# Attention with plain float32 values and probabilities, transposed memory kept in SBUF, and the last head's exponentials issued earlier

### Which function is being tuned?

```python
# 8 heads, two softmax maps per head, S = 1024 keys, 128 queries per core
q, k, v = columns of rmsnorm(x) @ w_in                 # q,k: (S, 8, 2, 64); v: (S, 8, 128)
s = q @ k.T * 64 ** -0.5 + rel_bias[bucket]            # per head and map, masked block-causally
p = softmax(s)
a = p[map 0] - lam * p[map 1]
o = rmsnorm(a @ v) * (1 - lambda_init)                 # per head, all float32
y_b = o @ w_b_proj                                     # branch B
y_a = multiscale_pool(xn @ w_in[:, :1024]) @ w_a_proj  # branch A
h = x + (g_a * y_a + g_b * y_b) @ w_out
ckv = rmsnorm(mem) @ w_ckv                             # mem: 256 rows; its keys are ck, its values cv
h = h + cross_attention(rmsnorm(h) @ w_cq, ckv) @ w_co
h = h + relu(rmsnorm(h) @ w_ff1) ** 2 @ w_ff2
```

### What does the change do?

Values and transposed probabilities are kept as plain float32, without a low part. An attend is now 8 plain float32 matmuls of 128 columns, and ScalarE's copy out of PSUM frees the bank. The transposed memory is written where it stays, in the half of the value buffer that fell free, and its store and its reload are gone. In the last head ScalarE no longer rounds weights ahead of its two exponentials, and VectorE takes fewer low parts between the two score steps.

```diff
-        VS = at("values_hi_lo", [P, 2 * ST, 2 * P], 64 * KB, F32R)
+        VS = at("values", [P, 2 * ST, P], 64 * KB)
-        ATH = at("probs_t_hi", [P, ST, P], 96 * KB, F32R)
-        ATL = at("probs_t_lo", [P, ST, P], 100 * KB, F32R)
+        AT = at("probs_t", [P, ST, P], 96 * KB)
-        MT = at("mem_t", [P, KT, MEM], 32 * KB)
+        MT = at("mem_t", [P, KT, MEM], 72 * KB)
...
# sync engine
-            for i in range(4):
-                sp.wait_ge(*in_sbuf("mem", i))
-            sp.dma_start(mem_scratch, MTS[:].rearrange("p k m -> p (k m)")).then_inc(mem_stored, 16)
...
-                    load_units(loaded, loaded + 2)
-                    loaded += 2
+                    load_units(loaded, loaded + 4)
+                    loaded += 4
                     sp.wait_ge(tensor_done, DONE["k", h, 0, 1])
-                    sp.dma_start(MT[:].rearrange("p k m -> p (k m)"), mem_scratch).then_inc(mem_t_loaded, 16)
-                    load_units(loaded, loaded + 2)
-                    loaded += 2
...
# tensor engine, attend
-                    v = VS[:, 2 * i + h % 2, :]
-                    mm(acc[:, 0:2 * P], ATH[:, i, :], v, start=(i == 0), stop=False)
-                    ins = mm(acc[:, 0:2 * P], ATL[:, i, :], v, start=False, stop=(i == ST - 1))
+                    ins = mm(acc[:, 0:P], AT[:, i, :], VS[:, 2 * i + h % 2, :], start=(i == 0), stop=(i == ST - 1))
...
# scalar engine
+            def probs_out(h, i):
+                finished("probs", h, i)
+                signal_free(A(AT[:, 4 * i:4 * i + 4, :], tiles(PS[BANK["probs", h, i][0]]), ACT.Copy), "probs", h, i)
...
-            act.wait_ge(bias_stored, 16)
             for i in range(4):
                 finished("mem", i)
-                    ins = A(MTS[:, k, :], PS[bank][:, n * MEM:(n + 1) * MEM], ACT.Copy,
+                    ins = A(MT[:, k, :], PS[bank][:, n * MEM:(n + 1) * MEM], ACT.Copy,
...
-            act.wait_ge(mem_t_loaded, 16)
+            for i in range(4):
+                act.wait_ge(*in_sbuf("mem", i))
+            act.wait_ge(tensor_done, DONE["k", HEADS - 1, 0, 1])
...
             h = HEADS - 1
             for m in range(2):
-                high_for("scores", h, m)
                 exp(h, m)
...
# vector engine
-            def bias_scores(h, m):
+            def bias_scores(h, m, ahead=None):
...
-                split_for("scores", h, m)
+                split_for("scores", h, m, ahead=ahead)
...
-            def probs_low(h):
+            def probs_splits(h):
                 for i in range(2):
-                    ks = slice(4 * i, 4 * i + 4)
-                    columns_low(ATH[:, ks, :], ATL[:, ks, :], "probs", h, i)
+                    split_for("probs", h, i)
...
-                signal_free(V.tensor_reduce(O[:, h, :], bank_of("attend", h)[:, 0:2 * P].rearrange(
-                    "p (l e) -> p e l", l=2), AX.X, ALU.add), "attend", h)
+                signal_free(V.tensor_scalar(O[:, h, :], bank_of("attend", h)[:, 0:P], 1.0, None, ALU.mult), "attend", h)
...
-            bias_scores(h, 0)
+            bias_scores(h, 0, ahead=0)
+            bias_scores(h, 1, ahead=0)
             split_for("ck", 0, 1, ahead=0)
-            bias_scores(h, 1)
```

More of the change, by code:

```diff
@@ L198, in v_job @@
     def v_job(pair, j):
-        _place(("v", pair, j), 2 + j % 2 if pair == 0 else j % 2, high=True)
+        _place(("v", pair, j), 2 + j % 2 if pair == 0 else j % 2)
         _step("v", pair, j, units=[FIRST[("v", pair)], FIRST[("v", pair)] + 1])
@@ L259, in _schedule @@
         for i in range(2):
-            _transposes("probs", h, i)
+            _transposes("probs", h, i, high=False)
         if last:
@@ L537, in build @@
         assert 4 * (BL + HEADS) + 4 * BL <= 12 * KB
-        MTS = at("mem_t_staged", [P, KT, MEM], shared)
         PB = at("pooled_staged", [P, 2, KT // 2 * P], shared + 8 * KB)
@@ L543, in build @@
         pooled_scratch = nc.dram_tensor("pooled_scratch", (P, GROUPS * KT * P), F32, kind="Internal").ap()
-        mem_scratch = nc.dram_tensor("mem_scratch", (P, KT * MEM), F32, kind="Internal").ap()
         banks = [ctx.enter_context(nc.psum_tensor(f"bank{b}", [P, HALF], F32)) for b in range(4)]
@@ L581, in build @@
         mem_loaded = sem("mem_loaded")
-        mem_stored = sem("mem_stored")
-        mem_t_loaded = sem("mem_t_loaded")
         mem_hi = sem("mem_hi")
@@ L732, in _ @@
             store_pooled(7)
-            for i in range(4):
-                sp.wait_ge(*in_sbuf("mem", i))
-            sp.dma_start(mem_scratch, MTS[:].rearrange("p k m -> p (k m)")).then_inc(mem_stored, 16)
-            sp.wait_ge(mem_stored, 16)
+            sp.wait_ge(bias_stored, 16)
             sp.dma_start(GATE[:], t["b_gate"][0].partition_broadcast(P)).then_inc(gate_bias_loaded, 16)
@@ L1284, in k_high, with signal_free, v_out @@
                 signal_high(A(KS[DH:P, 1, r], PS[half][DH:P, :], ACT.Copy), "k", h, half)
-            def v_high(pair, lo=0, hi=4):
+            def signal_free(ins, *what):
+                ins.then_inc(bank_free[BANK[what][0]], 1)
+            def v_out(pair, lo=0, hi=4):
                 for j in range(lo, hi):
@@ L1291, in v_high @@
                         n = 2 * j + i
-                        ins = A(VS[:, 2 * n:2 * n + 2, 0:P], tiles(PS[BANK["v", pair, j][0]])[:, 2 * i:2 * i + 2, :],
+                        ins = A(VS[:, 2 * n:2 * n + 2, :], tiles(PS[BANK["v", pair, j][0]])[:, 2 * i:2 * i + 2, :],
                                 ACT.Copy, scale=RS[:, C_X + n:C_X + n + 1])
-                    signal_high(ins, "v", pair, j)
+                    signal_free(ins, "v", pair, j)
             def exp(h, m):
@@ L1336, in _ @@
             x_roots(0)
-            v_high(0, 0, 1)
-            v_high(0, 1, 2)
+            v_out(0, 0, 1)
+            v_out(0, 1, 2)
             rstd_row(0)
@@ L1348, in _ @@
                 square(("mem", i), MN[:, i, :], MSQ[:], SS[:, C_MEM + i:C_MEM + i + 1])
-            v_high(0, 2, 3)
+            v_out(0, 2, 3)
             rstd_row(1)
@@ L1356, in _ @@
             k_high(0, 1)
-            v_high(0, 3, 4)
-            act.wait_ge(bias_stored, 16)
+            v_out(0, 3, 4)
             for i in range(4):
@@ L1391, in _ @@
                 for i in range(2):
-                    columns_high(ATH[:, 4 * i:4 * i + 4, :], "probs", h, i)
+                    probs_out(h, i)
                 k_high(h + 1, 1)
@@ L1397, in _ @@
                 if h in (1, 3, 5):
-                    v_high((h + 1) // 2)
-            act.wait_ge(mem_t_loaded, 16)
+                    v_out((h + 1) // 2)
+            for i in range(4):
+                act.wait_ge(*in_sbuf("mem", i))
+            act.wait_ge(tensor_done, DONE["k", HEADS - 1, 0, 1])
             for i in range(2):
@@ L1473, in _, with cv_out @@
             columns_high(AH[0][:, 0:4, :], "cq cols", 0)
-            def cv_high(i):
+            def cv_out(i):
                 finished("cv", i, 3)
@@ L1480, in _ @@
             columns_high(AH[0][:, 4:8, :], "cq cols", 1)
-            cv_high(0)
+            cv_out(0)
             for i in range(2):
@@ L1494, in _ @@
                 if i:
-                    cv_high(1)
+                    cv_out(1)
                 finished("cross out", i)
@@ L1670, in k_low, with v_splits @@
                                             ALU.subtract), "k", h, half)
-            def v_low(pair, lo=0, hi=4):
+            def v_splits(pair, lo=0, hi=4):
                 for j in range(lo, hi):
                     split_for("v", pair, j, ahead=None if pair else 0)
[L1675 to L1684, removed]
-            def bias_scores(h, m):
+            def bias_scores(h, m, ahead=None):
                 split_for("scores", h, m, ahead=0)
@@ L1740, in _ @@
             x_norm(0)
-            v_low(0, 0, 1)
+            v_splits(0, 0, 1)
             dve.wait_ge(rows_loaded, 16)
@@ L1750, in _ @@
             dve.wait_ge(bias_stored, 16)
-            v_low(0, 1, 2)
+            v_splits(0, 1, 2)
             k_scale(0, 0, ahead=0)
@@ L1761, in _ @@
             pool_group(3)
-            v_low(0, 2, 3)
+            v_splits(0, 2, 3)
             k_low(0, 1, ahead=0)
@@ L1767, in _ @@
             split_for("q", 0, 3, ahead=2)
-            v_low(0, 3, 4)
+            v_splits(0, 3, 4)
             def q_low(i):
@@ L1800, in _ @@
                 k_low(h + 1, 0)
-                probs_low(h)
+                probs_splits(h)
                 if h % 2 or h == HEADS - 2:
@@ L1819, in _ @@
                 if h % 2:
-                    v_low((h + 1) // 2)
+                    v_splits((h + 1) // 2)
                 if h == HEADS - 2:
@@ L1914, in _, with cv_splits @@
             columns_low(AH[0][:, 0:4, :], AL[0][:, 0:4, :], "cq cols", 0)
-            def cv_low(i):
+            def cv_splits(i):
                 split_for("cv", i, 3)
@@ L1924, in _ @@
             columns_low(AH[0][:, 4:8, :], AL[0][:, 4:8, :], "cq cols", 1)
-            cv_low(0)
+            cv_splits(0)
             for i in range(2):
```

(2 more changed lines are left out.)

### What did one profiled run look like?

One profiled execution on the slowest core, in us unless ns is written; L12 is line 12 of the kernel. 1 busy time (PEld: TensorE's weight loads), 2 busy tenths in 40 slices (PEclk: granted clock), 3 DMA queues, 4 the chain that ended last, 5 costly groups with the idle time before them and its releaser, 6 DMA issues.

```text
span 558.3 us, 7331 instructions; the slowest of 8 cores (540.6 to 558.3 us)
## 1 busy us (share of the span) xinstructions
PE 504.1 (90%) x2802; PEld 429.6 (77%) x2802; DVE 395.5 (71%) x494; ACT 288.4 (52%) x437; POOL 112.9 (20%) x77
## 2 busy tenths in 40 slices
PE   0989958999999999999997679999999898999995
PEld 0678945889988898889986679788888776887774
DVE  0879899777177814774277676999877488987785
ACT  1863624333133212331233689857786578987673
POOL 0599665152032401431121000000000000000000
PEclk9979989999999999999998798999999999999998
DMA  7945174672051601370079988997995599999981
GB/s 180 287 117 204 61 235 140 228 223 96 1 147 31 201 0 32 121 206 22 2 137 329 278 261 215 334 327 195 302 350 212 150 336 297 302 312 309 306 319 42
DMA packets 65666, 109.50 MB, mean 196 GB/s; under 512 B 3368, under 2 KB 25128, under 8 KB 65120
## 3 DMA queue, kind: packets, MB, share of 16 engines
q1 hardware_dynamic: 65488, 108.96, 63.8%
q10 hardware_dynamic: 144, 0.09, 0.1%
HBM read 105.32 MB, written 3.71 MB: 195 GB/s over the span
## 4 chain that ended last, share of the span: by engine, by line
PE 49%; DVE 20%; DMA 12%; ACT 8%; issue 7%; POOL 3%; SPq 0%; DVEq 0%; ACTq 0%; POOLq 0%
PE bank L857 14%; PE bank L859 14%; PE bank L858 14%; DVE w_lo L1557 10%; DMA w_raw<-in_w_ff 5%; ACT w_hi L1233 2%; DMA w_raw<-in_w_cq 2%; DMA x_t<-in_x_keys_t 2%; PE transpose_banks L882 2%; DMA w_raw<-in_w_ckv 2%; POOL x_rstd L813 1%; POOL w_hi L780 1%; ACT x_t_hi L1257 1%; DVE keys_hi_lo L1669 1%; DVE bank L1621 1%
## 5 line engine op out<-in xcount | busy, mean ns | idle before, releaser
L1557 DVE TENSOR_TENSOR w_lo<-w_raw,w_hi 128x1024 fp32r<-128x1024 f32 x170 | 211.9, 1284 | 36.1 <-POOL w_hi L780 18.4
L1233 ACT ACTIVATE w_hi<-w_raw 128x1024 fp32r<-128x1024 f32 x128 | 129.9, 1054 | 35.3 <-DMA w_raw<-in_w_ff 12.7
L780 POOL TENSOR_SCALAR w_hi<-w_raw 128x1024 fp32r<-128x1024 f32 x42 | 54.2, 1297 | 120.3 <-PE bank L859 78.1
L857 PE MATMUL bank<-w_hi,x_t_hi 128*128 128x256 f32 x256 | 74.6, 291 | 2.0 <-DVE w_lo L1557 2.0
L858 PE MATMUL bank<-w_lo,x_t_hi 128*128 128x256 f32 x256 | 73.5, 287 | 0.0
L859 PE MATMUL bank<-w_hi,x_t_lo 128*128 128x256 f32 x256 | 73.4, 287 | 0.0
L857 PEld LDWEIGHTS bank<-w_hi,x_t_hi 128*128 128x128 f32 x256 | 50.2, 196 | 3.2 <-DVE w_lo L1557 2.8
L857 PE MATMUL bank<-x_t_hi,w_hi 128*128 128x512 f32 x128 | 52.0, 406 | 0.4 <-DVE w_lo L1557 0.3
L859 PE MATMUL bank<-x_t_hi,w_lo 128*128 128x512 f32 x128 | 50.7, 396 | 0.0
L857 PE MATMUL bank<-w_hi,act_t_hi 128*128 128x512 f32 (+1 forms) x120 | 47.6, 397 | 3.4 <-DVE act_t_lo L1871 1.9
L858 PE MATMUL bank<-x_t_lo,w_hi 128*128 128x512 f32 x128 | 50.6, 395 | 0.0
(11 more groups left out here) (220 smaller groups left out, 1090.5 us busy)
## 6 DMA issues: line engine op xcount, KB each, us to landing
w_raw<-in_w_ff SPq DMA_DIRECT2D x64, 512.0 KB, 13.9
w_raw<-in_w_in SPq DMA_DIRECT2D x32, 512.0 KB, 7.8
w_raw<-in_w_gate SPq DMA_DIRECT2D x16, 512.0 KB, 7.3
w_raw<-in_w_ckv SPq DMA_DIRECT2D x16, 512.0 KB, 14.5
x_t<-in_x_keys_t SPq DMA_DIRECT2D x8, 512.0 KB, 12.0
bias_tile<-row_scratch SPq DMA_DIRECT2D x8, 512.0 KB, 5.4
w_raw<-in_w_b_proj SPq DMA_DIRECT2D x8, 512.0 KB, 7.7
w_raw<-in_w_a_proj SPq DMA_DIRECT2D x8, 512.0 KB, 11.8
```

What stands on the lines that cost most here:

```text
L780: nc.gpsimd.tensor_scalar(WH[slot][:], WR[RAW[u][0]][:], 1.0, 1.0, ALU.mult, ALU.mult).then_inc(w_hi, 1)
L857: mm(acc, ah, bh, start=start, stop=False)
L1233: A(WH[slot][:], WR[RAW[high][0]][:], ACT.Copy).then_inc(w_hi_act, 1)
L1557: V.tensor_tensor(WL[slot][:], WR[RAW[split][0]][:], WH[slot][:].bitcast(F32), ALU.subtract).then_inc(w_lo, 1)
```

### How fast was the old version?

| item | us |
|---|---|
| median of three runs | 560.76 (557.78 to 562.71) |
| the profiled execution's own time | 560.48 |
| span of its slowest core, which the profile shows | 558.3 |
| spans of the eight cores | 540.6 to 558.3 |
| TensorE matmul busy | 504.1 (90%) |
| VectorE busy | 395.5 (71%) |
| ScalarE busy | 288.4 (52%) |
| one low part of probabilities on VectorE (16 of them) | 0.681 |
| one low part of values on VectorE (32 of them) | 0.476 |
| reload of the transposed memory, 1024 KB, issue to landing | 14.0 |
| first attend matmul of one head to the first matmul after it | 288.29 to 290.20 |

### Faster or slower?

The kernel now needs 0.53% less time.

The changed kernel takes 557.76 us (median of 18 runs, 554.85 to 561.06) against 560.82 us: a ratio of 0.9947, with a 95% interval of 0.9929 to 0.9964. That is about 3 us faster, where 7 were forecast.

The account below looks back on a forecast made before the run. The prediction took TensorE as the limit in the heads and saw the gain in the last head, where TensorE idles and the DMA is nearly full. 4 + 2 + 1 us made 7 us, giving 553.5 us, range 545 to 560.5.

Parts of the forecast that it names:

- 4 us for the transposes: Last head: second exponential put ahead of roundings that wait for weights removes most of the transposes' 4.8 us wait; 4 us.
- 2 us for the DMA: Last head: the 1024 KB reload gone frees about 3 us of DMA, so weights land earlier; 2 us counted.
- 1 us for VectorE and the clock: Heads: VectorE loses low parts, about 26 us, but TensorE hardly waited for them; 1 us counted, clock included.
- The attend comes out even: Attend of each head: 8 plain float32 matmuls take about as much as the 16 before, 1.9 us.
- the rival of a slow plain float32 matmul: Attend: matmuls 592 ns apart, 4.7 us a head, 22 us over eight, end near 575 us; slower by over 1%: 0.07.

### Why was the prediction wrong?

The forecast was 7 us: 4 for the last head's transposes, which would no longer wait for probabilities once both exponentials went ahead of ScalarE's weight roundings, 2 for the reload's share of the DMA, and 1 for VectorE and the clock. Measured were 3 us. One core of each pair of cores ends some 12 us after the other, so mean spans of the cores are given as two numbers, first of the earlier, then of the later kind; their standard errors are 0.3 to 0.8 us.

**The main cause.** The change holds one part that wins and one that loses, and the forecast counted both as gains. With plain float32 and the reload gone, but the last head in its old order, the ratio to the kernel before was 0.9864; with plain float32 alone it was 0.9986. Their intervals (0.9824 to 0.9904 and 0.9951 to 1.0021) do not meet, so taking the reload and its store away is worth about 1.2%, nearly 7 us, in the old order; by the mean spans it is 4.4 and 5.5 us. Adding the new order of the last head to that brought 0.9921 on the same chip: the order costs about 0.6%, 3 us. Those two intervals overlap (0.9887 to 0.9955 for the new order), but the mean spans are 543.0 against 538.9 us and 555.1 against 552.0 us. The change, at 0.9947 in its first measurement, is the difference of the two.

**"4 us for the transposes": the step that failed.** The 4.8 us wait of the transposes did go, and the reason given for it, that the second exponential stands behind weights that land late, was right. But the new order alone, on the kernel before, measured 1.0025 (0.9985 to 1.0066), where 4 us would be 0.993. On VectorE it also put the first cross-key block's low parts behind both score steps, so TensorE, done with the second scores, now waits 2.6 us for them, and after that idle time the granted clock fell to 0.50, which is 1.2 GHz (rows below). On its slowest core the kernel before fell to the same level after its own waits in this head, so there the clock is no extra loss: its mean over the head's first 13 us is 0.87 before and after. With the new order alone another 1.2 us came back between the pooled projection and the heads' transposes, most of it a wait of the projection, reached earlier, for a low part of its weights (0.9 to 1.2 us). With only the cross-key low parts put back between the score steps, and the exponentials still ahead, the whole kernel had 0.9892 instead of 0.9921, and its spans were 5.6 and 6.5 us under the kernel before, as they were with the whole old order (5.6 and 6.9) and not as with the whole new one (1.6 and 3.8). So by these spans VectorE's half of the reordering costs about 4 and 3 us, and ScalarE's half, for which the 4 us were counted, gained nothing that can be told from zero. The diff showed the move of the low parts; the forecast priced ScalarE's side of the reordering and not VectorE's.

Clock by stretch on core 6 of the changed kernel (the last three columns are granted clock, DMA share, GB/s):

```profile
296.00:298.00 2.00, 0.47 (x3) 0.04 (x1) 1.49 (x3) 0.72 (x3) 0.00 (x0) 1.00 0.94 319
298.00:300.00 2.00, 0.97 (x4) 1.00 (x5) 2.00 (x3) 1.97 (x3) 0.00 (x0) 0.69 0.95 303
300.00:302.00 2.00, 2.00 (x12) 2.00 (x11) 1.93 (x5) 0.00 (x0) 0.00 (x0) 0.50 0.83 317
```

**"2 us for the DMA": too small, and not independent of the 4.** The forecast divided 1024 KB by the rate of the stretch from 297 us on, which gave 3 us of DMA, and kept 2 of them. The reload lies ahead of that stretch (issued at 282.2, landed at 296.2 us on the slowest core). As a delay of the weights behind it the 3 us were near the mark: without the reload the weight that held the second exponential landed 4.5 us earlier in the mean of the later cores and 2.2 us earlier on the earlier ones. What was missing is who else waited: ScalarE rounds the reloaded memory, VectorE makes its low parts, and only then takes the first scores, which came 1.5 us sooner on the later cores without the reload (5.8 instead of 7.3 us from first to second scores). What taking the reload away is worth also hangs on the order: by the mean spans 4.4 and 5.5 us in the old one, nothing and 1.8 us in the new one. That fits two terms that in part shorten the same wait, which the forecast added. With the reload gone and the old order, the transposes waited 0.7 us in the mean of the earlier cores and 2.5 us on the later ones, where with the reload and plain float32 alone it was 2.8 and 3.7 us, without any reordering.

**"1 us for VectorE and the clock": about right in size.** Plain float32 alone measured 0.9986 (0.9951 to 1.0021), with spans 1.3 and 1.4 us shorter. Eight attends that are 0.21 us shorter each make 1.7 us, so nothing is left for VectorE: its busy time fell by 22 us, and nearly all of that lay off the path.

**"The attend comes out even" and the rival of a slow plain float32 matmul.** Eight plain matmuls of 128 columns took 1.70 us, and the sixteen of 256 columns 1.91 us. The rival at 4.7 us a head did not occur: the 592 ns of a single plain matmul was a duration, not a distance between starts.

**What stays open.** The profiles place about 1.7 us of the new order's cost on the later cores in the last head, while their spans differ by 3.1 us (on the earlier cores 3.9 and 4.1 agree); how the rest arises after it was not tried. By the mean spans the new order costs nothing on top of plain float32 with the reload present (0.4 and 0.6 us less, within the errors), 1.7 and 0.5 us on top of the split values, and 4.1 and 3.1 us once the reload is gone; why it costs most then was not tried. These comparisons join sets of runs from two chips, each through its own runs of the kernel before. No run moved the reload to another place in its queue, and none took away its store alone, so bytes, place and store are not told apart.

### What carries over to other kernels?

When a change moves work on two engines, price the reordering on each of them, and try each half alone: here the half on ScalarE that the change was made for brought nothing, and the half on VectorE made the step that TensorE takes next wait for what was pushed back. Two terms that shorten the same wait are not added; ask what each leaves of it once the other is done. A transfer is to be priced by what stands behind it in its queue and on the engines that consume it, not by its bytes over the bandwidth alone.

### What did the runs show of the hardware that was not expected?

In all executions of the changed kernel's first measurement (18, with four pairs each) one core of each pair 0/1, 2/3, 4/5, 6/7 ended more than 5 us after the other; the means are 541.9 and 554.0 us. Which of the two it is changes from execution to execution. In the profile of the kernel before the later cores end 13.7 us after the others in the mean: 3.7 of these arise before the first scores (88.7 against 85.0 us), 2.0 in the seven heads, 3.6 in the last head up to the heads' transposes and 4.5 after it. The metric sees the later cores' waits alone. The Trainium skill, HBM Reference, section Specifications (TRN2), states that the two cores of a domain share its bandwidth; that the lateness comes in these pairs agrees with it, though no run here had one core of a pair alone.

A plain float32 matmul of 128 columns took 0.21 us in a row of eight (1.70 us / 8), and its trace shows it as two records (128 for the 64 matmuls of eight heads). The Trainium skill, FP8 and Floating Point Precision, section TensorE Precision Notes, speaks of four passes through the array for true FP32. The distance fits that roughly: a float32r matmul of 256 columns stood 0.12 us apart, so four passes of 128 columns would be some 0.24 us, an estimate.
